# First block in two token streams: tokens 0 to 127 up to the norm first, the stages of tokens 128 to 255 between the first 103 expert slots

## What was changed

The query, key, value and xbc projections, the convolution and the inputs of the scan stay joint for 256 tokens, and the xbc tiles come in another order. All else of the first block becomes two streams of 128 tokens. The first stream (u = 0) runs z, attention, the scan, g, the products with w_attn, w_ssd and w_out and the norm, each with 128 moving columns, and goes on to the first gather. The second stream (u = 1) does its own z, g, attn, ssd and out tiles, which are fetched from HBM a second time, its eight heads and its sixteen pairs between the slots 0 and 102, by fixed slot numbers; five of its g tiles run ahead of slot 0. Each of the eight query tiles is fetched once for each half. The weight tiles of the streams and those of the second block are now one list of entries through the ring. The gathers get six buffers in slots 0 to 47, seven to slot 105, then eight and at last seven, as before from slot 200 on; several of them are at new places in SBUF.

```diff
-STREAM = [("q", 1, 4), ("k", 1, 4), ("v", 1, 4), ("xbc", 1, 12), ("z", 1, 8), ("g", 1, 8),
-          ("attn", 1, 4), ("ssd", 2, 4), ("query", 1, 8), ("out", 1, 4),
-          ("rec_in", 1, 8), ("rec_out", 1, 4), ("up0", 1, 16), ("down0", 4, 4),
...
+STREAM = [("q", 4), ("k", 4), ("v", 4), ("xbc", 12), ("z", 8), ("g", 8), ("attn", 4), ("ssd", 8), ("out", 4), ("query", 8),
+          ("rec_in", 8), ("rec_out", 4), ("up0", 16), ("down0", 16),
+          ("att_in", 7), ("uk_uv", 1), ("att_out", 4), ("up1", 16), ("down1", 16)]
...
+XBC_ORDER = (8, 9, 10, 11, 0, 1, 2, 3, 4, 5, 6, 7)
...
+QUERY_AT = {2: 8, 3: 14, 4: 28, 5: 44, 6: 60, 7: 76, 8: 104, 9: 109, 10: 124, 11: 140, 12: 156, 13: 172, 14: 188, 15: 200}
...
+def head_at(h):
+    return 3 + 4 * h
+def batch_at(q):
+    return 42 + 4 * q
+BATCHES = PAIRS // 2
+VAR_SLOT = head_at(HEADS - 1) + 8
+G_TILES, Z_TILES = 0, 38
+ATTN_TILES, NORM_SLOT, SSD_TILES, OUT_TILES = 72, 78, 83, 92
+LN_SLOT = 97
+def sparse_stage(n):
+    heads = [h for h in range(HEADS)]
+    out = []
+    out += [("transpose", h) for h in heads if n == head_at(h) + 3]
+    out += [("attend", h) for h in heads if n == head_at(h) + 4]
+    out += [("norm", h) for h in heads if n == head_at(h) + 6]
+    out += [("scores", h) for h in heads if n == head_at(h)]
+    return out
+def front_tiles(n):
+    if G_TILES <= n < G_TILES + 3:
+        return [("g", 5 + n - G_TILES, 1)]
+    if Z_TILES <= n < Z_TILES + 8:
+        return [("z", n - Z_TILES, 1)]
+    if ATTN_TILES <= n < ATTN_TILES + 4:
+        return [("attn", n - ATTN_TILES, 1)]
+    if SSD_TILES <= n < SSD_TILES + 8:
+        return [("ssd", n - SSD_TILES, 1)]
+    if OUT_TILES <= n < OUT_TILES + 4:
+        return [("out", n - OUT_TILES, 1)]
+    return []
+def second_tiles(n):
+    for name, first, tiles in (("rec_in", 140, 8), ("rec_out", 161, 4), ("up0", 170, 16), ("down0", 186, 16),
+                               ("att_in", 208, 7), ("att_out", 243, 4), ("up1", 252, 3)):
+        if first <= n < first + tiles:
+            return [(name, n - first, 0)]
+    return []
...
+    for name, tiles in (("z", 8), ("g", 8), ("attn", 4), ("ssd", 8), ("out", 4)):
+        add(name, range(tiles), 0)
+    add("g", range(1), 1)
+    add("query", range(2), 0)
+    add("g", range(1, 5), 1)
+    for n in range(SLOTS_ALL):
+        out += [("query", j % HEADS, j // HEADS) for j in pick_at(QUERY_AT, n)]
+        out += front_tiles(n) + second_tiles(n)
+    add("up1", range(3, 9), 0)
...
-FIRST_BUFFERS, ALL_FROM = (7, 3, 4, 5), 8
-ALL_BUFFERS, FEWER_BUFFERS, FEWER_FROM = (0, 7, 1, 3, 2, 4, 6, 5), (0, 1, 2, 4, 5, 6, 7), 200
...
+WIDE_FROM, LATE_FROM, FEWER_FROM = 48, 106, 200
+BUFFERS = 10
+BUFFER_CYCLES = ((0, (3, 4, 5, 6, 8, 9)), (WIDE_FROM, (3, 4, 5, 6, 8, 9, 7)),
+                 (LATE_FROM, (0, 1, 2, 5, 6, 7, 3, 4)), (FEWER_FROM, (0, 1, 2, 4, 5, 6, 7)))
...
+            def front_tile(u, name, i):
+                e = ENTRY_OF[name, i, u]
+                groups = FRONT_GROUPS.get(name, 1)
+                t, g = i // groups, i % groups
+                n = FRONT[name, t, u]
+                if g == 0:
+                    if n >= 2:
+                        pe.wait_ge(S(f"front_taken{n % 2}"), n // 2)
+                    else:
+                        wait_evacuated(pe, "xbc", 10 + n)
+                slot, before = PLACES[e]
+                pe.wait_ge(S(f"tile_landed{slot}"), 16 * (before + 1))
+                if (name, i) == ("attn", 0):
+                    pe.wait_ge(S("ya_ready"), u + 1)
+                w, o = weights(e).rearrange("p (k n) -> p k n", k=DC), front_bank(u, name, t)
+                for c in range(2):
+                    for k in range(DC):
+                        kk = g * DC + k
+                        if name == "ssd" and t == 0 and c == 0:
+                            pe.wait_ge(S("ys_ready"), 4 * GROUPS * u + kk + 1)
+                        if name == "out" and t == 0 and c == 0:
+                            wait_front_taken(pe, u, "ssd", k // 2)
+                        src = H[:, kk, us(u)] if name in ("z", "g") else \
+                            YA[u][:, kk, :] if name == "attn" else YS[u][:, kk, :] if name == "ssd" else MIX[u][:, kk, :]
+                        mm = pe.matmul(o[:, c * P:(c + 1) * P], w[:, k, c * P:(c + 1) * P], src,
+                                       start=(g == 0 and k == 0 and (c == 0 or groups == 1)),
+                                       stop=(g == groups - 1 and k == DC - 1), skip_group_check=groups > 1)
+                mm.then_inc(S(f"front_made{n % 2}" if g == groups - 1 else "front_part"), 1)
...
+            def late_products(pair):
+                o = open_bank(pe, ("yp", pair))
+                pe.wait_ge(S("ssd_w"), PAIRS + pair + 1)
+                for e in range(2):
+                    h = 2 * pair + e
+                    y, w = o[64 * e:64 * e + 64, 0:P], SEG(1, pair)[:, e, :]
+                    for t in range(TT):
+                        mm = pe.matmul(y, XDT[:, t, 64 * h:64 * h + 64], w[:, t * P:(t + 1) * P], start=(t == 0), stop=(t == 1))
+                made(mm, ("yp", pair))
...
+                for stage, h in sparse_stage(n):
+                    {"transpose": attend_transpose, "attend": attend, "norm": norm_sum, "scores": scores}[stage](1, h)
+                for q in range(BATCHES):
+                    if n in (batch_at(q) + 2, batch_at(q) + 3):
+                        late_products(2 * q + n - batch_at(q) - 2)
+                if n == NORM_SLOT + 2:
+                    for g in range(GROUPS):
+                        group_sum(1, g)
+                for name, i, u in front_tiles(n):
+                    front_tile(u, name, i)
...
-                if n < 3:
-                    ssd_tile(1, 5 + n)
-                if 3 <= n < 7:
-                    out_tile(1, n - 3)
...
+            def buffer_opened(b):
+                if b in (4, 5):
+                    settle()
+                    wait_made(pool, ("xs", 7))
+                    pool.wait_ge(S("y_taken"), PAIRS)
+                if b == 6:
+                    pool.wait_ge(S("y_made"), PAIRS)
+                if b == 8:
+                    pool.wait_ge(S("ys_gated"), PAIRS)
+                if b == 9:
+                    wait_front_taken(pool, 0, "ssd", 3)
+                if b == 3:
+                    pool.wait_ge(S("rows_stored"), 16)
+                if b == 7:
+                    wait_made(pool, ("o", 1, HEADS - 1))
+                if b in (0, 1, 2):
+                    wait_made(pool, ("v1", 1))
...
+            def late_front(n):
+                if n == 0:
+                    dve.wait_ge(S("g_ready"), 1)
+                for h in range(HEADS):
+                    if n == head_at(h) + 7:
+                        head_var(1, h)
+                    if n == head_at(h) + 2:
+                        da_combine(1, h)
+                    if n == head_at(h) + 1:
+                        da_scores(1, h)
+                if n == VAR_SLOT + 1:
+                    head_norms(1)
+                for q in range(BATCHES):
+                    if n in (batch_at(q) + 1, batch_at(q) + 2):
+                        weigh(1, 2 * q + n - batch_at(q) - 1)
+                    if n in (batch_at(q) + 6, batch_at(q) + 7):
+                        gate_out(1, 2 * q + n - batch_at(q) - 6)
+                if n == ATTN_TILES:
+                    dve.wait_ge(S("g_ready"), 2)
+                    dve.wait_ge(S("seg_ready"), 3 * SSD_HEADS)
+                if ATTN_TILES < n <= ATTN_TILES + 4:
+                    attn_out(1, n - ATTN_TILES - 1)
+                if n == NORM_SLOT + 1:
+                    for g in range(GROUPS):
+                        add_squares(1, g)
+                if n in (NORM_SLOT + 4, NORM_SLOT + 5):
+                    for g in (0, 1):
+                        group_norm(1, 2 * (n - NORM_SLOT - 4) + g)
+                for t in range(4):
+                    if n == SSD_TILES + 2 * t + 2:
+                        ssd_taken(1, t)
+                if OUT_TILES < n <= OUT_TILES + 4:
+                    out_taken(1, n - OUT_TILES - 1)
+                if n == LN_SLOT + 1:
+                    center(1)
+                if n == LN_SLOT + 4:
+                    normed_chunks(1)
...
-                if n == 0:
-                    pick_pairs(1)
-                if n == 2:
-                    pick_experts(1)
-                if n in (1, 3):
-                    ssd_taken(1, 2 + n // 2)
-                if 5 <= n < 9:
-                    out_taken(1, n - 5)
...
+                late_front(n)
+                for i in pick_at(KEYS_AT, n):
+                    pick_keys(i)
```

More of the change, by code:

```diff
@@ new lines, with pick_at @@
+GATE_EXP_AT = {1: 4, 2: 24, 3: 30, **{j: 16 * j - 17 for j in range(4, PICKS)}}
+MOVED = 8
+def pick_at(table, n):
+    return [j for j, slot in table.items() if slot == n]
+def head_at(h):
[15 more added lines that the diff above has]
+    return out
@@ L127, in previous, with plan_front @@
```

(171 more changed lines are left out.)

1155 lines of the change are left out of this document (507 added, 648 removed).

## What the kernel has to compute

```
h = x * (1 + scale1) + shift1
q, k, v, z, xbc, dt, g = split(h @ w_in)          # widths 1024 1024 1024 2048 3072 32 2048
y_attn = diff_attention(q, k, v) @ w_attn         # 8 heads, causal over 256 tokens, rms norm of each head
xs, b_in, c_in = split(silu(causal_conv4(xbc)))   # the convolution reaches 3 tokens back
y = ssd_scan(xs, dt, a, b_in, c_in) + d_skip * xs # 32 heads, causal over the tokens, one chunk of 256
y_ssd = group_rms_norm(y * silu(z)) @ w_ssd       # 2048 -> 1024
mixed = (sigmoid(g_a) * y_attn + sigmoid(g_s) * y_ssd) @ w_out
x = layer_norm(ALPHA * x + gate1 * mixed)         # "the norm" of the title
h2 = x * (1 + scale2) + shift2
# sparse layer: each token picks 8 heads x 16 = 128 of 16384 experts by its query's key scores
y_ffn = sum_k softmax_k * gelu(expert_u[e_k] . h2) * expert_v[e_k]
x = layer_norm(ALPHA * x + gate2 * y_ffn)
# second block: a recurrent mixer and an MLP, then attention over selected keys and an MLP
x = x + rglru(rms(x)); x = x + mlp0(rms(x)); x = x + dsa(rms(x)); x = x + mlp1(rms(x)); out = rms(x)
```

## Where the time went without the edit

| | before |
|---|---|
| time, median of 3 runs | 1814.46 us |
| span of the profiled execution | 1810.3 us |
| TensorE busy | 1560.7 us (86%) |
| VectorE busy | 907.8 us (50%) |
| ScalarE busy | 567.8 us (31%) |
| GpSimd busy | 332.0 us (18%) |
| moved by DMA | 564.06 MB, mean 312 GB/s |
| first gather issued | 470.3 us |
| last gather issued | 1311.6 us |

### Profiler output for the unedited kernel

How to read it: one execution, slowest core, us unless ns; L and a number is a source line. 1 busy time by engine, 2 the same in 40 slices (tenths; PEclk the granted TensorE clock), 3 DMA queues, 4 the chain that set the end, 5 groups by cost and what they waited for, 6 DMA issues and landing times.

```text
span 1810.3 us, 28054 instructions
## 1 busy us (share of the span) xinstructions
PE 1560.7 (86%) x11164; PEld 1248.0 (69%) x11164; DVE 907.8 (50%) x2354; ACT 567.8 (31%) x1558; POOL 332.0 (18%) x319
## 2 busy tenths in 40 slices
PE   4999999999989677655796888596889999999998
PEld 4888878889855233111464777472579999989998
DVE  5742474652657666666867754568454210331200
ACT  0111224840244333533464221237433110132000
POOL 0100000000133333444233321234300000020000
PEclk9999999999999787868898899896999999999999
DMA  9862448381498999999999999999987988756884
GB/s 399 359 263 94 141 116 258 117 328 47 159 408 338 421 420 422 420 420 420 378 398 413 421 420 421 421 391 373 411 339 242 326 293 296 256 184 213 287 294 137
DMA packets 85586, 564.06 MB, mean 312 GB/s; under 512 B 8864, under 2 KB 17600, under 8 KB 18000
## 3 DMA queue, kind: packets, MB, share of 16 engines
q0 software_dynamic: 39776, 289.46, 39.1%
q1 hardware_dynamic: 38000, 248.70, 37.5%
q10 hardware_dynamic: 7680, 24.11, 4.1%
HBM read 558.01 MB, written 4.23 MB: 311 GB/s over the span
## 4 chain that ended last, share of the span: by engine, by line
PE 65%; DMA 18%; DVE 9%; ACT 6%; issue 2%; POOL 1%; ACTq 0%; SPq 0%; DVEq 0%
PE PS L1091 30%; PE PS L745 15%; DMA AUX<-in_peer_uv_dram,SCR 7%; DMA ring<-in_stream_dram 6%; PE PS L1058 5%; DMA CONV<-in_peer_uv_dram,SCR 4%; PE PS L945 2%; PE PS L967 2%; PE PS L809 2%; PE PS L784 1%; DVE AUX L2478 1%; PE PS L1004 1%; ACT PROJ L1712 1%; DVE CONV L2478 1%; PE PS L1133 1%
## 5 line engine op out<-in xcount | busy, mean ns | idle before, releaser
L1091 PEld LDWEIGHTS PS<-H,ring 128*128 128x128 f32 x2176 | 253.2, 196 | 27.6 <-issue 26.7
L1091 PE MATMUL PS<-H,ring 128*128 128x128 f32 x2176 | 259.9, 281 | 5.3 <-DMA ring<-in_stream_dram 4.3
L1058 PE MATMUL PS<-AUX,PROJ 64*64 64x512 f32 x904 | 150.9, 749 | 129.6 <-ACT PROJ L1712 129.2
L745 PE MATMUL PS<-H,ring 128*128 128x256 f32 x1056 | 240.3, 389 | 0.0
L745 PEld LDWEIGHTS PS<-H,ring 128*128 128x128 f32 x1056 | 204.8, 196 | 37.7 <-issue 9.4
L1091 PEld LDWEIGHTS PS<-PROJ,ring 128*128 128x128 f32 x1760 | 200.3, 193 | 23.4 <-issue 12.0
L1091 PE MATMUL PS<-PROJ,ring 128*128 128x128 f32 x1760 | 205.9, 277 | 8.0 <-DMA ring<-in_stream_dram 7.5
L1466 POOL DMA_INDIRECT AUX<-in_peer_uv_dram,SCR x122 | 135.7, 1112 | 299.2 <-PE PS L1058 262.8
L2478 DVE CUSTOM_DVE_ANT_0 AUX<-AUX,PROJ 128x1024 f32<-128x1024 f32 x122 | 148.4, 1222 | 62.4 <-DMA AUX<-in_peer_uv_dram,SCR 62.1
L1058 PEld LDWEIGHTS PS<-AUX,PROJ 64*64 64x64 f32 x904 | 28.0, 152 | 211.8 <-ACT PROJ L1712 199.8
L2478 DVE CUSTOM_DVE_ANT_0 CONV<-CONV,PROJ 128x1024 f32<-128x1024 f32 x100 | 123.2, 1240 | 69.4 <-DMA CONV<-in_peer_uv_dram,SCR 69.2
(11 more groups left out here) (405 smaller groups left out, 2070.9 us busy)
## 6 DMA issues: line engine op xcount, KB each, us to landing
ring<-in_stream_dram SPq DMA_DIRECT2D x172, 1024.0 KB, 6.9
AUX<-in_stream_dram SPq DMA_DIRECT2D x52, 1024.0 KB, 4.9
AUX<-in_ada_dram POOLq DMA_DIRECT2D x16, 1024.0 KB, 9.7
PROJ<-in_ada_dram ACTq DMA_DIRECT2D x4, 1024.0 KB, 19.9
AUX<-in_ada_dram SPq DMA_DIRECT2D x4, 1024.0 KB, 20.1
AUX<-in_stream_dram ACTq DMA_DIRECT2D x4, 1024.0 KB, 13.5
PROJ<-in_stream_dram ACTq DMA_DIRECT2D x3, 1024.0 KB, 37.7
bias_skewed<-AUX ACTq DMA_DIRECT2D x1, 3072.0 KB, 40.9
```

The lines of the kernel that those rows point to most:

```text
L745: mm = pe.matmul(acc(n, c), w[:, k, c * P:(c + 1) * P], src[:, g * DC + k, :], start=(g == 0 and k == 0 and (c == 0 or groups == 1)), stop ...
L1058: mm = pe.matmul(y_half(t, r)[64 * c:64 * c + 64, :], DIAG[turn % ND][rows, :], UV[b][rows, D + 512 * c:D + 512 * (c + 1)], start=(k == 0) ...
L1091: mm = pe.matmul(acc2(u, n)[:, c * P:(c + 1) * P], w[:, k, c * P:(c + 1) * P], src, start=(g == 0 and k == 0 and (c == 0 or groups == 1)), ...
```

## Timing with the edit

Slower: a run takes 6.1% more time than it did.

The changed kernel takes 1924.9 us, the median of three runs (1923.7 to 1925.46), where it took 1814.46 before: a ratio of 1.0612, 95% interval 1.0593 to 1.0631. It is 110 us slower; forecast were 9 us less.

What follows compares the result with a forecast made beforehand. TensorE was taken to bound the kernel until the first gather and in the last 490 us, transfers between; 1814 - 98 (earlier gather) + 87 (refetched tiles) + 0 = 1803, say 1805 us, range 1770 to 1838.

Steps and rivals of the forecast that it cites:

- The first gather about 98 us earlier: Ahead of the first gather at 470 us: 128-column tiles, halved work and fewer waits bring it about 98 us earlier.
- TensorE's saving: Ahead of the first gather: 63 us from 20 tiles with 128 columns, 30 us from halved heads, scan products and transposes.
- The waits: Ahead of the first gather: about 15 us less waiting for ScalarE's Silu and VectorE's normalisation, perhaps 10 us of new waits.
- 35 tiles more between the gathers, 87 us: Between the gathers: some 35 refetched tiles of 1.05 MB at 420 GB/s cost 87 us of a transfer-bound stage.
- TensorE's added work there: Between the gathers: some 120 us more TensorE work, 75 of it from 20 tiles, fits into its idle time.
- At the most 10 us more of lost transfer time, which the start of the slots gives back: Between the gathers: late attention, scan and fewer buffers lose 10 us of transfer time, offset by 10 at the slots' start.
- The 10 us that the start of the slots was to give back: At the start of the slots: 10 us less, as the second half's ssd, out and norm no longer stand in the way.
- Six or seven buffers instead of eight, a small part of those 10 us: Between the gathers: fewer gather buffers counted within the 10 us allowed for lost transfer time.
- The last stretch stays: The last 490 us, bound by TensorE (475 busy), stay as they are.
- The other side: First 103 slots: starved gathers run at 90% instead of 97%, some 30 us lost, 1835 us; chance of slower overall 0.37.

## Review

### Why the prediction was wrong

**The cause.** The kernel is 110 us slower since the second stream's heads and scan stages were put between the expert slots with their engines at most one slot apart, and the takings of its weight tiles too: VectorE or ScalarE took a result of an engine that was behind it in its list, stood still until that one caught up, and the next dot product, gelu and diagonal of the expert slots stood with it. Gather buffers came free late, and the transfers of slots 0 to 103 fell from 402 to 329 GB/s. Shown: with the same work, bytes and buffers, and only the slot numbers of these stages set one or two further apart, the kernel took 1859.4 us instead of 1924.9, and the transfers of that stretch ran at 380 GB/s; VectorE's wait for the decays of the scan fell from 65.4 to 4.4 us. With the late heads and scan left out altogether it took 1836.7. The larger part of the 110 us, 86, is this lost transfer time; the rest is the weights fetched twice (86) less the earlier start (70), and some 10 us of smaller losses.

**The first gather about 98 us earlier.** It came 69 us earlier. TensorE's saving was nearly right: 346 us busy between 115 us and the first gather before, 261.7 after, 84 less where 93 were forecast. The waits went the other way, 5 us less in sum forecast and 16 more measured: TensorE stood still 9 us before and 25 after. One wait of 13.1 us is for the first weights of the scan. Ahead of them ScalarE stands 8.3 us, which the trace puts down to the 3 MB store of the bias table, 37.5 us from issue (242.4 us) to landing. In the kernel before, the same store was issued at 259.9 us and took 40.9, and ScalarE began with the scan only at 319.1, 18 us after its landing, so the longer attention phase had hidden it. The release is inferred, and no run moved that store.

**35 tiles more between the gathers, 87 us.** This term came out. 28.9 MB more in slots 0 to 103 are 69 us at 420 GB/s, and from slot 104 to slot 252 the stages took 554.3 us at 403 GB/s where they took 531.7 at 407, 7 MB more, or 17 us; 86 us in all. TensorE's added work there, put at 120 us, was 132 (781 us busy instead of 649).

**At the most 10 us more of lost transfer time, which the start of the slots gives back.** This step failed, and with it the sum. The 10 us were an allowance that nothing in the traces was given for; only TensorE's work was weighed against its idle time, and room there was (327 of 457 us busy, VectorE 248, ScalarE 218). What the shares don't show is that a slot's chain, dot to gelu to diagonal to sum to next gather, runs through all four engines in order, and that a foreign stage with a hand-over one slot away ties them to that distance. The lost time grew from 13 to 99 us. Of the 86 us more, 65 went when the hand-overs were set apart (25.9 in the slots of the heads, 28.5 in those of the scan and the z tiles, 10.2 in those of the last tiles). With these gone, 22 more went with the loads of Exp's and Gelu's tables (51 table loads in slots 0 to 103 instead of 16, 1.28 us each); TensorE's granted clock was higher there too, 0.90 against 0.87, and its part in the 22 us is open. Without either, the lost transfer time of the stretch is 13 us (367.6 us at 405 GB/s), as in the kernel before. The 10 us that the start of the slots was to give back did come where nothing else stood in the way: with late heads and scan left out, slots 0 to 39 took 125.2 us instead of 134.8, with as many bytes moved (52 MB against 51).

**Six or seven buffers instead of eight, a small part of those 10 us.** In the kernel before, fewer buffers alone cost 22 us (1836.5 us). In the changed kernel, of which no run had eight there, the transfers ran at 405 GB/s with six and seven once the stages left the chain alone, so the buffers can have cost little in it.

**The last stretch stays.** It did, within 5 us.

**The other side.** The strongest way named was the right one, late stages starving the gathers, but priced at 90% of the rate, 30 us lost and 1835 us. The measured rate of the first 104 slots was 329 of 420, or 78%, and 86 us were lost. The range ended at 1838 and had to be far wider on that side.

The sum as it came out, by the starts of the dot products: 1810 - 70 (earlier start of slot 0) + 69 (bytes to slot 103) + 86 (lost transfer time) + 23 (slots 104 to 251) + 5 (end) = 1923 us, the profiled span being 1922.7.

Even a version without the lost time is no gain: with the stages apart and Exp replaced by Identity in the second stream's heads and scan, so that the table loads fall away, it takes 1837.6 us, 24 us more than before. 70 us earlier at the front don't pay for 86 us of weights fetched twice in a stage that the transfers bound. The prediction set the same two terms against each other, and with 98 us where 69 were to be had it took them for a gain of 11.

### What to carry to other kernels

Before work is put into the idle time of a stage, ask for each of its hand-overs how far ahead the taking engine stands in its list, and let it take the result only when the giving engine has passed that point, two slots later where one slot was too tight here (65 us). Busy shares of 48 to 72%, as here, say nothing on that: judge such a stage by the chain that frees its buffers. And count bytes first: time won ahead of a stage that transfers bound is worth its length minus the time of all bytes moved into that stage.

### What the runs showed of the hardware

A swap of ScalarE's tables costs kernel time even where ScalarE is half idle: with 28 loads fewer the kernel was 28 us faster, and with the stages apart and 31 fewer still 22 us, 0.7 to 1.0 us for a load of 1.28 us. In the changed kernel the load stands between two activations and nothing else does (timeline of ScalarE):

```profile
526.61 0.19 ACT L1846 ACTIVATION_READ_ACCUMULATOR SCR<-SCR 128x1 f32 x1
526.82 1.28 ACT L1850 ACT_TABLE_LOAD   x1
528.11 0.20 ACT L1850 ACTIVATE small<-small 128x1 f32<-128x1 f32 x1
```

The Trainium skill, page "ScalarE: Activation LUTs", section "What ACT_TABLE_LOAD costs", states about 1283 ns for the load and about 1380 ns more for a drain at every switch to another set. The trace agrees on the load; of the drain nothing is to be seen here: 0.02 us lie between the activation before and the load, 0.01 us between the load and the activation behind it. At all 51 loads of slots 0 to 103 the gap ahead is at most 0.03 us; at 40 the gap behind is at most 0.02, and at the other 11, with 0.4 to 1.8 us, ScalarE waits for VectorE or TensorE.
